# The mixer of a two-layer hybrid backbone in another order of units

### Which function is being tuned?

```python
mod = silu(cond) @ w_mod + b_mod                 # 6 * 1024 columns
h = x * (1 + scale1) + shift1
z = h @ w_in       # qa ka va ra gda | qb kb vb | conv a, gate | 3 merge gates
A: o, state = gla_bidir(...)                     # linear attention, chunks of 64
   y_a = (norm(o) * silu(ra)) @ w_br_gla
B: y_b = softmax_attention(qb, kb, vb) @ w_br_na # latent: window, bias, 128 cached keys
C: y_c = silu(ln(conv31(a * sigmoid(gate)))) @ w_br_cv
mix = (sig(g0) * y_a + sig(g1) * y_b + sig(g2) * y_c) @ w_out
x = layer_norm(alpha * x + gate1 * mix)
h = x * (1 + scale2) + shift2
x = layer_norm(alpha * x + gate2 * ffn(h))       # layer 0 dense SwiGLU, layer 1: 8 experts, top 2
```

### What was edited?

The convolution units follow v. Taps follow each quarter of r, qk and kb and then stand between the recurrence steps. Each gate unit is two steps, one per group; scores, softmax and values of the context group, and the turning of the convolution, move between them, with buffers of their own (`Pm0`, `PT0`). A modulation unit's product and its turning come apart. At the start the weight loads no longer wait for the small vectors, the conditioning loads straight into columns, and layer 0's v takes both groups in one pass. Cut to its core:

```diff
-MSPLIT = ("v", "vb", "r", "cva", "cvg", "qk", "kb", "qb")
+MSPLIT = ("v", "cva", "cvg", "vb", "r", "qk", "kb", "qb")
...
+        Pm0, PT0 = glog, gates[:, 5120:6144]
...
@@ the weight queue
-                if i == 1:
-                    sp.wait_ge(vecs_in, 16 * 14)
+                if name == ("mod", 0, EARLY[-1]):
+                    sp.dma_start(x[:, 0:D], a["x_prompt"][0]).then_inc(x_in, 16)
+                    sp.dma_start(x[:, D:2 * D], a["x_sample"][0]).then_inc(x_in, 16)
...
@@ TensorE, from the gate units on
-                mgate(0)
-                mod_unit(l, 8, mrow)
+                mgate(0, 0)
+                mod_turn(l, 7, mrow)
+                mgate(0, 1)
+                mgate(1, 0)
                 gla_scores(0)
-                mgate(1)
-                mod_unit(l, 9, mrow)
+                mod_mm(l, 8)
+                mgate(1, 1)
                 gla_states(0)
-                mgate(2)
-                gla_out(0)
-                mgate(3)
-                gla_turn(0)
-                mgate(4)
-                gla_scores(1)
-                mgate(5)
-                gla_states(1)
-                gla_out(1)
-                gla_turn(1)
-                turned(("kbtok", l), [kbT[:, j * T:j * T + P] for j in range(4)])
...
+                mod_turn(l, 8, mrow)
+                mgate(2, 0)
+                gla_out(0)
+                mgate(2, 1)
+                pe.wait_ge(P_ready, G * l + 1)
+                for i in range(2):
+                    turned(("PT", l, 0, i), [Pm0[:, (4 * i + j) * P:(4 * i + j + 1) * P] for j in range(4)])
+                mod_mm(l, 9)
+                mgate(3, 0)
+                mod_turn(l, 9, mrow)
+                gla_turn(0)
+                copied("vb", l, 0)
+                na_values(0, PT0)
+                mgate(3, 1)
+                gla_scores(1)
+                mgate(4, 0)
+                gla_states(1)
+                mgate(4, 1)
+                gla_out(1)
+                mgate(5, 0)
                 for g in range(G):
                     pe.wait_ge(conv_summed, l + 1)
                     turned(("cvtok", l, g), [acc[:, g * 512 + j * P:g * 512 + (j + 1) * P] for j in range(4)])
+                gla_turn(1)
+                mgate(5, 1)
...
@@ VectorE
+                early_lo(DFIRST["vb", l] + 3)
+                conv_taps(0, 1)
+                tap = 1
+                for kind in ("r", "qk"):
+                    for j in range(4):
+                        early_lo(DFIRST[kind, l] + j)
+                        conv_taps(tap, tap + 1)
+                        tap += 1
...
+                for j in range(4):
+                    early_lo(DFIRST["kb", l] + j)
+                    conv_taps(tap, tap + 1)
+                    tap += 1
...
-                gla_prepare(0)
-                conv_taps(0, 12)
+                gla_args(0)
+                conv_taps(tap, tap + 3)
+                gla_operands(0)
+                conv_taps(tap + 3, tap + 6)
                 gla_mask(0)
                 gla_carry(0)
+                softmax_args(0)
+                conv_taps(tap + 6, tap + 8)
+                softmax_scale(0)
+                gla_result(0)
+                gla_args(1)
+                gla_squares(0)
+                conv_taps(tap + 8, tap + 10)
                 gla_norm(0)
-                gla_prepare(1)
-                conv_taps(12, 22)
+                gla_operands(1)
+                conv_taps(tap + 10, tap + 14)
                 gla_mask(1)
+                conv_taps(tap + 14, tap + 18)
                 gla_carry(1)
+                conv_taps(tap + 18, TAPS)
+                gla_result(1)
+                gla_squares(1)
                 gla_norm(1)
-                conv_taps(22, TAPS)
+                conv_norm()
...
-                conv_norm()
-                softmax(0)
-                softmax(1)
+                softmax_args(1)
+                softmax_scale(1)
```

More of the change, by code:

```diff
@@ L113, in mod, with modT @@
     def mod(l, i):
-        p("mod", l, i), p("modT", l, i)
+        p("mod", l, i)
         u(("mod", l, i), ("mod", l, i))
+    def modT(l, i):
+        p("modT", l, i)
     def w_token(l, name):
@@ L120, in w_token, with mg @@
         u((name, l), (name, l, G - 1))
-    def mg(l, n):
-        p("mg", l, 0, n), p("mg", l, 1, n)
-        u((MG[n], l), ("mg", l, 1, n))
+    def mg(l, n, g):
+        p("mg", l, g, n)
+        if g == G - 1:
+            u((MG[n], l), ("mg", l, 1, n))
     for i in EARLY:
-        mod(0, i)
+        mod(0, i), modT(0, i)
     for l in range(DEPTH):
         if l:
-            mod(l, 4)
+            modT(l, 3), mod(l, 4)
         for g in range(G):
@@ L144, in plan @@
             mod(l, 4)
+        w_token(l, "vb")
+        if l == 0:
+            modT(l, 4)
+        w_token(l, "r")
         p("gda", l), p("q", l), p("k", l)
@@ L149, in plan @@
         p("glog", l, 0), p("glog", l, 1)
+        if l == 0:
+            modT(l, 5)
         p("kb", l, 0), p("kb", l, 1), u(("kb", l), ("kb", l, 1))
+        mod(l, 6)
         p("rope", l)
-        mod(l, 6)
         p("cum", l, 0), p("cum", l, 1)
+        modT(l, 6)
         p("qb", l, 0), p("qb", l, 1), u(("qb", l), ("qb", l, 1))
         mod(l, 7)
-        mg(l, 0)
-        mod(l, 8)
-        p("keT", l, 0), p("att", l, 0, 0), p("att", l, 0, 1)
-        mg(l, 1)
+        mg(l, 0, 0)
+        modT(l, 7)
+        mg(l, 0, 1)
+        mg(l, 1, 0)
+        p("keT", l, 0), p("att", l, 0, 0), p("att", l, 0, 1)
+        mod(l, 8)
+        mg(l, 1, 1)
+        p("kv", l, 0, 0), p("kv", l, 0, 1)
+        p("sc", l, 0, 0), p("sc", l, 0, 1)
+        modT(l, 8)
+        mg(l, 2, 0)
+        p("o", l, 0)
+        mg(l, 2, 1)
+        p("PT", l, 0, 0), p("PT", l, 0, 1)
         mod(l, 9)
[L161 to L164, removed]
+        mg(l, 3, 0)
+        modT(l, 9)
         p("oT", l, 0)
-        mg(l, 4)
+        p("attT", l, 0)
+        mg(l, 3, 1)
         p("keT", l, 1), p("att", l, 1, 0), p("att", l, 1, 1)
-        mg(l, 5)
+        mg(l, 4, 0)
         p("kv", l, 1, 0), p("kv", l, 1, 1)
-        p("o", l, 1), p("oT", l, 1)
+        mg(l, 4, 1)
+        p("o", l, 1)
+        mg(l, 5, 0)
+        p("cvtok", l, 0), p("cvtok", l, 1)
+        p("oT", l, 1)
+        mg(l, 5, 1)
+        p("cvT", l, 0), p("cvT", l, 1)
         p("kbtok", l), p("kctxT", l), p("bias", l, 0), p("bias", l, 1)
[L172 to L175, removed]
         for i in range(4):
@@ L212, in plan @@
                     p("aT", i - 1, 0), p("aT", i - 1, 1)
+                    if i - 1 in EARLY[:-1]:
+                        modT(1, i - 1)
                 if i in EARLY:
@@ L457, in build @@
         h_split = sem("h_split")
-        consts_in, x_in, vecs_in, wgda_in, gup_in = (sem(n) for n in ("consts_in", "x_in", "vecs_in", "wgda_in", "gup_in"))
+        consts_in, x_in, vecs_in, wgda_in, gup_in, ident_in, c_in = (
+            sem(n) for n in ("consts_in", "x_in", "vecs_in", "wgda_in", "gup_in", "ident_in", "c_in"))
         state_in, bias_in, ctx_in, vctx_in, ln_in, router_in = (
@@ L611, in _ @@
                     await_product(sp, *LAST[before])
-                if name[0] not in ("mod", "wg", "wu", "wd") and name[-1] == 1 and SLOT[i] == RING - 1:
+                if i >= UIDX["v", 1] and SLOT[i] == RING - 1:
                     await_product(sp, "Y", 1, 1)
@@ L784, in copied, with vectors, mod_mm @@
                 await_copied(pe, *name)
[L787 to L795, removed]
+            def vectors():
+                pe.wait_ge(vecs_in, 16 * 12)
+                o_ = claim("vecs")
+                tr(o_[:, 0:128], rows[:, 0:P], ident)
+                tr(o_[:, 128:252], rows[0:124, P:2 * P], ident[0:124, 0:124])
+                full(tr(o_[:, 252:376], rows[0:124, 2 * P:3 * P], ident[0:124, 0:124]), "vecs")
+            def mod_mm(l, i):
                 w = arrived(("mod", l, i))
@@ L827, in columns @@
                             ks = slice(k * T + g * P, k * T + (g + 1) * P)
+                            if kind == "v" and i == 0 and k == 0:
+                                pe.wait_ge(h_split, g + 1)
                             ins = split_mm([(outs_[g][:, 0:fn], slice(c * fn, (c + 1) * fn))], h_hi[:, ks], rest[:, ks],
@@ L833, in columns, with turned_x @@
                         ins.then_inc(part_used, 1)
+            def turned_x(l, g):
+                for h in range(2):
+                    turned(("hT", l, g, h), [x[:, g * D + (4 * h + j) * P:g * D + (4 * h + j + 1) * P] for j in range(4)])
+            pe.wait_ge(ident_in, 16)
             for i in EARLY:
-                mod_unit(0, i, mrow)
+                mod_mm(0, i), mod_turn(0, i, mrow)
+                if i == 0:
+                    vectors()
+                if i == EARLY[-2]:
+                    pe.wait_ge(x_in, 32)
+                    for g in range(G):
+                        turned_x(0, g)
             for l in range(DEPTH):
@@ L842, in _ @@
                 if l:
-                    mod_unit(l, 4, mrow2)
```

(261 more changed lines are left out.)

100 lines of the change are left out of this document (43 added, 57 removed).

### What did one profiled run look like?

The page is one execution under the profiler, slowest core; times in us unless marked ns, Lnnn a source line. Parts: engine busy times, 40 slices in busy tenths (PEclk is TensorE's granted clock), DMA queues, the critical chain, the costliest instruction groups (busy, mean ns, idle before and its releaser), DMA issues.

```text
span 2111.2 us, 23689 instructions
## 1 busy us (share of the span) xinstructions
PE 1916.6 (91%) x9110; PEld 1431.0 (68%) x9110; DVE 1405.7 (67%) x1431; ACT 1074.5 (51%) x1009; POOL 29.9 (1%) x53
## 2 busy tenths in 40 slices
PE   4999959869996999869689999999999999999995
PEld 1875444447884874444368888888888888888884
DVE  1446574334455446672458888888988889888896
ACT  2442221234442451221157777777777777777772
POOL 1000010000000000000000000000000000000000
PEclk8999979979998999979879999999999999999998
DMA  9565422445546555313349999999999999999991
GB/s 348 193 233 206 151 85 94 163 159 197 208 180 243 182 182 204 136 40 110 121 170 367 346 352 340 358 364 346 358 343 355 363 333 366 348 356 340 355 367 72
DMA packets 226989, 529.58 MB, mean 251 GB/s; under 512 B 4824, under 2 KB 7328, under 8 KB 226928
## 3 DMA queue, kind: packets, MB, share of 16 engines
q1 hardware_dynamic: 160256, 365.96, 48.0%
q10 hardware_dynamic: 63504, 152.97, 19.8%
q0 software_dynamic: 3168, 9.80, 1.5%
HBM read 526.10 MB, written 2.62 MB: 250 GB/s over the span
## 4 chain that ended last, share of the span: by engine, by line
PE 88%; DVE 6%; ACT 3%; issue 2%; DMA 1%; ACTq 0%; POOL 0%; DVEq 0%; SPq 0%; POOLq 0%
PE ps L813 19%; PE ps L815 19%; PE ps L814 19%; PE ps L746 15%; PE ps L767 2%; PE ps L770 2%; PE ps L769 2%; PE ps L803 2%; PE ps L1146 2%; PE ps L780 2%; DVE arena L1847 1%; PE ps L1174 1%; ACT arena L1267 1%; PE ps L1046 1%; DMA ring<-in_w_mod 1%
## 5 line engine op out<-in xcount | busy, mean ns | idle before, releaser
L2114 DVE TENSOR_TENSOR arena_r<-ring,arena_r 128x2048 fp32r<-128x2048 f32 x224 | 512.0, 2292 | 100.3 <-ACT arena_r L1562 95.5
L1562 ACT ACTIVATE arena_r<-ring 128x2048 fp32r<-128x2048 f32 x224 | 429.0, 1916 | 85.8 <-PE ps L815 85.8
L813 PE MATMUL ps<-arena_r 128*128 128x512 f32 x1128 | 447.4, 397 | 22.4 <-DVE arena_r L1622 14.1
L814 PE MATMUL ps<-arena_r 128*128 128x512 f32 x1128 | 440.6, 391 | 0.0
L815 PE MATMUL ps<-arena_r 128*128 128x512 f32 x1128 | 411.8, 391 | 0.0
L2114 DVE TENSOR_TENSOR ring_r<-ring,ring_r 128x2048 fp32r<-128x2048 f32 x112 | 256.6, 2291 | 42.7 <-ACT ring_r L1562 41.6
L813 PEld LDWEIGHTS ps<-arena_r 128*128 128x128 f32 x1128 | 213.7, 189 | 67.1 <-issue 23.2
L813 PE MATMUL ps<-ring_r,arena_r 128*128 128x512 f32 (+1 forms) x592 | 239.1, 404 | 20.7 <-DVE ring_r L1622 8.3
L815 PEld LDWEIGHTS ps<-arena_r 128*128 128x128 f32 x1128 | 213.3, 189 | 46.5
L814 PEld LDWEIGHTS ps<-arena_r 128*128 128x128 f32 x1128 | 213.5, 189 | 43.8
L1562 ACT ACTIVATE ring_r<-ring 128x2048 fp32r<-128x2048 f32 x112 | 214.7, 1917 | 45.4 <-PE ps L815 43.1
(11 more groups left out here) (237 smaller groups left out, 1940.6 us busy)
## 6 DMA issues: line engine op xcount, KB each, us to landing
ring<-in_moe_w_gate SPq DMA_DIRECT2D x56, 2048.0 KB, 7.7
ring<-in_moe_w_up ACTq DMA_DIRECT2D x48, 2048.0 KB, 7.7
ring<-in_moe_w_down SPq DMA_DIRECT2D x32, 2048.0 KB, 7.7
ring<-in_w_in SPq DMA_DIRECT2D x28, 2048.0 KB, 10.3
ring<-in_w_mod SPq DMA_DIRECT2D x24, 2048.0 KB, 8.2
ring<-in_moe_w_down ACTq DMA_DIRECT2D x24, 2048.0 KB, 7.8
ring<-in_moe_w_up SPq DMA_DIRECT2D x8, 2048.0 KB, 7.7
ring<-in_ffd_w_gate SPq DMA_DIRECT2D x5, 2048.0 KB, 9.9
```

What stands on the lines that cost most here:

```text
L813: mm(o_, hi, w_hi[:, n], start=start, stop=False)
L814: mm(o_, hi, w_lo[:, n], start=False, stop=False)
L1562: act_(e_part(j)[0], raw_part(j), ACT.Copy).then_inc(part_hi, 1)
L2114: V.tensor_tensor(w_lo, raw_part(j), w_hi.bitcast(F32), ALU.subtract).then_inc(part_lo, 1)
```

### How long did it take before?

| | |
|---|---|
| three executions, us | 2113.53, 2116.68, 2114.42 |
| profiled execution, us (span) | 2113.33 (2111.2) |
| busy: TensorE, VectorE, ScalarE, us | 1916.6, 1405.7, 1074.5 |
| stretch 264 to 317 us: TensorE, VectorE busy, us; TensorE's granted clock | 29.32, 38.97; 0.71 |
| stretch 158 to 211 us: the same | 50.53, 35.29; 1.00 |
| stretch 897 to 950 us: the same | 33.89, 41.67; 0.75 |
| one subtraction of a quarter unit (L1622), mean ns | 1203 |

### Faster or slower?

The edit saved 3.7% of the run time.

The changed kernel takes 2035.22 us (median of 2035.06 to 2035.64) against 2113.98 us for the kernel before on the same chip: ratio 0.9627, 95% interval 0.961 to 0.9644, or 78.8 us less. The profiled execution spans 2033.0 us against 2111.2.

What follows compares the result with a forecast made beforehand. TensorE was taken to bound the kernel, busy for 1916.6 of 2111.2 us. Savings of 50 + 15 + 12 + 4 - 7 = 74 us gave 2040 us, between 2014 and 2068, with faster at 0.93.

Steps and rivals of the forecast that it cites:

- the wait behind the last gate unit: In each mixer, filling TensorE's stretches of 46.7 and 45.8 us behind the gates saves about 25 us a layer, 50 together.
- VectorE had room under the gates: VectorE is under 70% busy in the gate units, so most of the moved taps and context softmax fits there.
- Earlier attention values: Computing attention values earlier in the mixers was to give 4 us.
- Modulation products and turnings apart: Putting other products between each modulation unit's copy and turning should save 15 of 23.2 us of TensorE waits.
- Start, 7 us earlier to the first projection: Without the 15.1 us wait for vectors the first projection begins 7 us earlier; with both groups in one pass, 12.
- A charge of 7 us for splits and taps together in r, qk and kb: VectorE's split and tap per quarter take 11.2 us a unit, close to TensorE's need; 7 us lost over both layers.

### Why was the prediction right, and where it was not?

**The main cause: the wait behind the last gate unit, 49.5 of 78.9 us. Right in mechanism, close in size.** The prediction read two stretches of 46.7 and 45.8 us in which TensorE waited for VectorE's taps, norms and softmaxes, and gave 25 us a layer for filling them. With the taps and the order of products both put back and all else left changed, the kernel saved 29.4 us instead of 78.9, so these two parts are worth 49.5 us. The stretch behind the last gate fell from 46.7 to 11.3 us, and the gate units grew by 8.3 us, as products moved in front of it, so 46.7 - 11.3 - 8.3 = 27.1 us went in layer 0, and 26.0 in layer 1. Within this the prediction kept 15 us for the products inside and 6 of waiting, 21; what stayed was 11.3 + 8.3 = 19.6 us a layer, of which 2.4 are waiting.

**VectorE had room under the gates. Right.** It was busy for 66.3 of 102.6 us of gate units before and for 77.9 of 110.9 after, while TensorE did not stop once in them. Both halves were needed: with the taps alone put back TensorE waited 11.8 us in each layer for the last nine taps and the kernel took 2062.11 us; with the order alone put back it waited 31.7 us in all for norms and softmax and the kernel took 2072.27 us. The prediction did not say that the halves help each other: added alone to the kernel with both put back, the taps brought 13.5 us and the order 24.5, together they brought 49.5.

**Earlier attention values, 4 us. Too large, and no cost of its own.** The attention values of the context group were part of the order put back, so they lie within the 49.5 us. In layer 0 the branches and the output product took 86.5 us with the order put back, 85.3 changed: 1.2 us.

**Modulation products and turnings apart, 15 us. Right for the kernel before.** The waits of turnings for ScalarE's copies fell from 23.2 to 3.6 us; putting the turnings back beside their products, with taps and order already back, cost 14.0 us. In the changed order the same edit costs 30 us, with waits of 32.1 us. Among layer 0's gate units these waits were 5.6 us, against 2.5 before: one product began at 215.69 us and its turning only at 222.49, as ScalarE had exponentials, two table loads, a square root and three reads of other products in front of that copy, and took them in the order of the program. The Trainium skill has this order too (TensorE: Matmul & The Clock Gate, "Architectural detail: the array is 16× 32×32, not 1× 128×128": VectorE and ScalarE queues are strictly first in, first out). So the separation is worth more after the other two changes than before them.

**Start, 7 us earlier to the first projection. Wrong in size.** The first split product moved from 47.12 to 42.85 us, 4.3 us. The 15.1 us wait for the vectors was not all to be had: the DMA engines were busy for 97% of the first 53 us before, at 348 GB/s, and 100% after, at 354. The product on the last of the four modulation weights that the projection needs, with the inputs ahead of it in the queue, began at 33.13 us instead of 35.78. A wait at the start was read as idle time, where most of it was transfers.

**A charge of 7 us for splits and taps together in r, qk and kb. Wrong: it cost nothing that shows.** The estimate of 11.2 us of VectorE per unit put it level with TensorE. Between 50 and 156.5 us after, TensorE was busy for all of the 106.5 us and VectorE for 65.7. With the taps put back into the gate stage, layer 0's first gate unit came 113.6 us after the first split product, and 113.6 us in the changed kernel too, so the taps among the splits cost nothing that shows there; from the first branch product to layer 1's first gate unit it was 458.8 us with the taps put back and 458.9 changed. Before, TensorE had waited between 50 and 172 us for 4.7 us on ScalarE's copies and 4.2 us at the second group's projection. The copies' waits went with the turnings, the other with both groups in one pass.

**The sum.** 50 + 15 + 12 + 4 - 7 = 74 was forecast, 2040 us; 78.8 us came, 2035.22 us. With the parts put back in turn, taps and order brought 49.5 us (50 + 4 forecast), the turnings 14.0 (15), and all that was left, the start and one pass for both groups among it, 15.4 (12 - 7 = 5). That the total came so near is in part luck: the charge that did not come outweighed the start and the attention values, which were put too high. What of the 15.4 us comes from the order of the projections, which had no term, stays open.

### What carries over to other kernels?

Where the matrix engine runs dry behind a dense stage, look at what the other engines could have done beneath that stage: both the vector work and the small products that consume it have to move; here one alone brought 13.5 or 24.5 us of 49.5. A product whose operand another engine must copy first should have an independent product between; how much that saves depends on what stands in the copying engine's queue, so measure it in the final order. A wait at the start on small vectors is worth only the time in which the DMA engines really idle.

### What did the runs show that was not expected?

- TensorE's busy time fell too, from 1916.6 to 1904.4 us, with 9110 records of matmuls before and 9109 after. Behind the last gate its granted clock was 0.67 before and 0.85 after, and 1.00 in the gate units. After the waits, eight records of a turning took 1.97 us before, at the lower level of 1.2 GHz; sixteen take 1.75 us at 306.22 us after, behind the two branch products that fill TensorE, at the higher level of 2.4 GHz. The Trainium skill describes these levels (TensorE: Matmul & The Clock Gate, "What's actually happening": a gate passes half or all of the pulses according to how busy TensorE has been). From the first gate unit to the first branch product TensorE's busy time fell by 4.2 and 2.5 us in the two layers, to 119.9 us, with 613 records there instead of 590, while the granted clock rose from 0.90 and 0.91 to 0.99. Another 2.9 us fell ahead of the first gate unit, where the clock did not rise (0.95 before, 0.93 after), so not all of the 12.2 us is shown to come from the clock.
- ScalarE does more table loads in the new order, 61 against 52, 78.2 us against 66.7 in all, as exponentials, square roots and sigmoids now alternate. Each took 1283 ns; the Trainium skill (ScalarE: Activation LUTs, "What ACT_TABLE_LOAD costs") gives the same figure. Four of them lie on the chain of waits after, 1.28 us each, two of these ahead of the convolution's last activations (L1527); the chain before had six.
